# Late input projection: weight blocks held stationary, 416 token rows moving, value columns last

### What does this kernel compute?

```
def _mix_prompt(x, w_in, w_out, sinks, lb, hg_norm_w):
    rq, rk, rv, rg, hq, hf, hi, hgt, sq, sk, sv = _project(x, w_in)   # (rows x 1024) @ (1024 x 2560)
    ...   # retention, HGRN2 and sliding-window heads, in chunks of 128 tokens
    m = _merge(o_r, rg, o_h, hgt, o_s, hg_norm_w, w_out, x.dtype)     # output projection
...
for l in range(DEPTH):
    m, a, b, c, d = _mix_prompt(xp, w_in[l], w_out[l], ...)
    xp = _post_block(xp, m, ln_mix_g[l], ln_mix_b[l], w_up[l], w_down[l], ln_ffn_g[l], ln_ffn_b[l])
```

### What does the change do?

In each layer the late projection has 20 units instead of 40: ten groups of 256 columns by two blocks of 128. The weight block is stationary and the 416 token rows of tiles 5 to 8 move. The product comes out with columns on partitions. ScalarE copies it to `l_flat`, TensorE transposes it in four pieces into the same PSUM bank in the middle of the next unit, and ScalarE copies the transposed rows to `l_out` in two copies; two DMAs store them. The groups are taken in the order `LATE_COLS`, with the two value groups last, and tile 5's front columns are loaded at the end of step 3. The low part of group 3 moves from VectorE to GpSimd, and in the steps ScalarE's work for place "c" stands behind its copies of the probabilities.

```diff
+LATE_AT = EARLY * P
+LATE_W = TOK - LATE_AT
+LATE_T = TILES - 1 - EARLY
+LATE_COLS = (0, 2, 3, 4, 6, 7, 8, 9, 1, 5)
+LATE_FRONT = LATE * (GROUPS_B - 2) - 1
-PLACES = {(-1, "p"): 3, (-1, "q"): 2, (0, "a1"): 3, (0, "a2"): 2, (0, "c"): 2, (0, "d"): 2, (0, "e"): 1}
-PLACES |= {(s, x): n for s in (1, 2, 3) for x, n in (("a1", 2), ("a2", 2), ("c", 2), ("d", 1))}
-PLACES |= {(4, "a1"): 2, (4, "c"): 2}
+PLACES = {(-1, "p"): 2, (-1, "q"): 1, (0, "a1"): 2, (0, "a2"): 1, (0, "c"): 1, (0, "e"): 1}
+PLACES |= {(s, x): 1 for s in (1, 2, 3, 4) for x in ("a1", "a2", "c")}
-LOW_DVE = (1, 2, 3)
+LOW_DVE = (1, 2)
...
             def late_unit(l, v):
...
                 for k in range(KT):
-                    last = three(ps[0:rows, 6 + v % 2, 0:GROUP_B], u_hi[:, k, tok], u_lo[:, k, tok],
-                                 hi[:, k, :], lo[:, k, :], k == 0, k == KT - 1)
+                    if k == KT // 2 and v:
+                        late_turn(l, v - 1)
+                    last = three(ps[:, 6 + v % 2, 0:LATE_W], hi[:, k, cols], lo[:, k, cols],
+                                 u_hi[:, k, tok], u_lo[:, k, tok], k == 0, k == KT - 1)
                 last.then_inc(late_ready, 1)
+
+            def late_turn(l, v):
+
+                pe.wait_ge(late_flat, UNITS_B * l + v + 1)
+                for i in range(LATE_T + 1):
+                    rows = P if i < LATE_T else ROWS_S
+                    last = transpose(ps[0:rows, 6 + v % 2, i * P:i * P + P], l_flat[:, i * P:i * P + rows], P)
+                last.then_inc(late_turned, 1)
...
-                copy(l_out[n % 3][0:rows, :], ps[0:rows, 6 + v % 2, 0:GROUP_B]).then_inc(late_free, 1)
+            def flatten_late(l, v):
+                n = UNITS_B * l + v
+                act.wait_ge(late_ready, n + 1)
+                copy(l_flat[:], ps[:, 6 + v % 2, 0:LATE_W]).then_inc(late_flat, 1)
+
+            def rows_late(l, v):
+
+                n, w = UNITS_B * l + v, LATE_T * P
+                act.wait_ge(late_turned, n + 1)
+                if n >= 2:
+                    act.wait_ge(l_stored[n % 2], late_stored(n - 2))
+                copy(l_out[n % 2][:, 0:w], ps[:, 6 + v % 2, 0:w])
+                copy(l_out[n % 2][0:ROWS_S, w:w + P], ps[0:ROWS_S, 6 + v % 2, w:w + P]).then_inc(late_free, 1)
...
                     for v in late:
-                        store_late(l, v)
-                        if v in HIGH_AT and place != "d":
+                        if v:
+                            rows_late(l, v - 1)
+                        flatten_late(l, v)
+                        if v in HIGH_AT and (place != "c" or step == 0):
                             split_late(l, HIGH_AT[v])
...
                         window_norm(f, "B")
-                        if step < 4:
-                            dense(step, "c")
                         window_weights(f)
                         if g:
                             gates_sigmoid(g)
+                        if step < 5:
+                            dense(step, "c")
...
+                    if s == 3:
+                        rows_stored(LATE_FRONT)
+                        next_h(5)
...
-                    if g and step != 4:
+                    if g:
                         rotate(g)
                     if f:
-                        for G in LOW_BEFORE.get(step, ())[1:]:
+                        for G in LOW_THEN.get(step, ()):
                             split_late(l, G)
                         levels(f, h)
-
-                        if step == 4:
-                            rotate(g)
```

More of the change, by code:

```diff
@@ L40 @@
 GROUPS_B = COLS // GROUP_B
-LATE = TILES - EARLY
+LATE = GROUP_B // P
+LATE_AT = EARLY * P
+LATE_W = TOK - LATE_AT
+LATE_T = TILES - 1 - EARLY
 UNITS_B = LATE * GROUPS_B
+LATE_COLS = (0, 2, 3, 4, 6, 7, 8, 9, 1, 5)
+LATE_FRONT = LATE * (GROUPS_B - 2) - 1
 RQ, RK, RG, HQ, HF, HGT, SQ, SK, SV = 0, 128, 256, 512, 768, 1024, 1280, 1792, 1920
@@ L180 @@
 assert sum(PLACES.values()) == UNITS_B + KT
-LOW_BEFORE = {1: (4, 5), 2: (6, 7), 3: (8,)}
-LOW_AFTER = {3: (9,)}
-HIGH_AT = {LATE * (G - 1) + 1 - (G == 8): G for G in range(2, GROUPS_B)}
-LOW_DVE = (1, 2, 3)
+LOW_BEFORE = {1: (4,), 2: (6,), 4: (9,)}
+LOW_THEN = {0: (3,), 1: (5,), 2: (7,), 3: (8,)}
+LOW_AFTER = {}
+HIGH_AT = {LATE * (G - 1): G for G in range(2, GROUPS_B)}
+LOW_DVE = (1, 2)
 SILU_LATE = (4, 5, 6)
@@ L461, in build @@
         wl_raw = [place(f"wl_raw{i}", [P, KT, GROUP_B], F32, D0 + at)[0] for i, at in enumerate((8192, 16384))]
-        l_out = [place(f"l_out{i}", [P, GROUP_B], F32, D0 + 32768 + 1024 * i)[0] for i in range(3)]
+        l_flat = place("l_flat", [P, LATE_W], F32, D0 + 32768)[0]
+        l_out = [place(f"l_out{i}", [P, 4 * P], F32, X0 + 127008 + 2048 * i)[0] for i in range(2)]
         at = D0 + 16384
@@ L599, in build @@
         late_ready = sem("late_ready")
+        late_flat = sem("late_flat")
+        late_turned = sem("late_turned")
         late_free = sem("late_free")
-        l_stored = [sem(f"l_stored{i}") for i in range(3)]
+        l_stored = [sem(f"l_stored{i}") for i in range(2)]
         wo_in = [sem(f"wo_in{i}") for i in range(2)]
@@ L757, in stored, with late_block @@
             return 16 * (v // NHO + 1)
-        def late_tile(v):
-            return v // LATE, EARLY + v % LATE
+        def late_block(v):
+            return v // LATE, v % LATE
         def late_stored(n):
-            return 16 * (n // 3 + 1)
+            return 32 * (n // 2 + 1)
         def up_no(l, b, f, c):
@@ L887, in load_late @@
                     sp.wait_ge(wi_lo_done, GROUPS * (l + 1))
-                sp.dma_start(wl_raw[G % 2][:], A["w_in"][l, :, G * GROUP_B:(G + 1) * GROUP_B]
+                at = LATE_COLS[G] * GROUP_B
+                sp.dma_start(wl_raw[G % 2][:], A["w_in"][l, :, at:at + GROUP_B]
                              .rearrange("(k p) c -> p k c", p=P)).then_inc(wl_in[G % 2], 16)
             def store_late(l, v):
-                (G, t), n = late_tile(v), UNITS_B * l + v
+                (G, b), n = late_block(v), UNITS_B * l + v
+                at = LATE_COLS[G] * GROUP_B + b * P
                 sp.wait_ge(late_free, n + 1)
-                sp.dma_start(A["hscr"][t * P:t * P + tile_rows(t), G * GROUP_B:(G + 1) * GROUP_B],
-                             l_out[n % 3][0:tile_rows(t), :]).then_inc(l_stored[n % 3], 16)
+                sp.dma_start(A["hscr"][LATE_AT:SEQ, at:at + P].rearrange("(i p) c -> p i c", p=P),
+                             l_out[n % 2][:, 0:LATE_T * P].rearrange("p (i c) -> p i c", i=LATE_T)).then_inc(l_stored[n % 2], 16)
+                sp.dma_start(A["hscr"][SEQ:TOK, at:at + P], l_out[n % 2][0:ROWS_S, LATE_T * P:LATE_T * P + P])\
+                    .then_inc(l_stored[n % 2], 16)
             def mixer_constants(l):
@@ L1130, in dense, with rows_stored @@
                     for v in late:
-                        store_late(l, v)
                         if v % LATE == LATE - 1 and v // LATE + 2 < GROUPS_B:
                             load_late(l, v // LATE + 2)
+                        if v:
+                            store_late(l, v - 1)
                     for unit in out:
                         load_wo(l, unit + 2)
[L1137 to L1149, removed]
+                def rows_stored(v):
+                    n = UNITS_B * l + v
+                    for m in range(n - 1, n + 1):
+                        sp.wait_ge(l_stored[m % 2], late_stored(m))
                 def step(s):
@@ L1154, in step @@
                     dense(s, "a1")
-                    if s == 4:
-                        first_late_rows()
                     dense(s, "a2")
                     if s == 4:
+                        dense(s, "c")
+                        load_wo(l, 0)
+                        load_wo(l, 1)
+                        store_late(l, UNITS_B - 1)
+                        rows_stored(UNITS_B - 1)
                         next_v(5)
-                        dense(s, "c")
-                        late_rows()
                     if s != 3 and s + 2 < TILES:
@@ L1438, in late_unit @@
             def late_unit(l, v):
[L1439 to L1442, removed]
+                (G, b), n = late_block(v), UNITS_B * l + v
+                cols, tok = slice(b * P, b * P + P), slice(LATE_AT, TOK)
+                if b == 0:
                     pe.wait_ge(wl_hi_done, GROUPS_B * l + G + 1)
@@ L1790, in mix_step @@
                     dense(step, "e")
+                    if step == 4:
+                        late_turn(l, UNITS_B - 1)
                     if h:
@@ L2107, in split_late @@
                 copy(wl_hi[G % 2][:], wl_raw[G % 2][:]).then_inc(wl_hi_done, 1)
-            def store_late(l, v):
-                (G, t), n = late_tile(v), UNITS_B * l + v
-                rows = tile_rows(t)
+            def flatten_late(l, v):
+                n = UNITS_B * l + v
                 act.wait_ge(late_ready, n + 1)
-                if n >= 3:
-                    act.wait_ge(l_stored[n % 3], late_stored(n - 3))
```

(15 more changed lines are left out.)

### What did one profiled run look like?

One profiled execution on the slowest core, in us unless ns is written; L12 is line 12 of the kernel. 1 busy time (PEld: TensorE's weight loads), 2 busy tenths in 40 slices (PEclk: granted clock), 3 DMA queues, 4 the chain that ended last, 5 costly groups with the idle time before them and its releaser, 6 DMA issues. The chain is left out here.

```text
span 2548.1 us, 45931 instructions
## 1 busy us (share of the span) xinstructions
PE 2429.4 (95%) x18822; PEld 2311.2 (91%) x18822; DVE 1629.9 (64%) x2556; ACT 983.4 (39%) x1779; POOL 1095.6 (43%) x1014
## 2 busy tenths in 40 slices
PE   8999988899999999999999999887999999999998
PEld 8998876688999999999999988766989999999997
DVE  3126778646855566878741367785488555677777
ACT  3226556433322223333432365564442222333333
POOL 0026767621455553344200277576315555534350
PEclk9999999889999999999999999998999999999999
DMA  5443222272233368567543523231722333865765
GB/s 183 155 150 111 94 75 79 68 201 89 76 111 102 101 229 292 177 250 270 195 154 135 166 92 96 73 95 53 219 80 77 103 110 114 290 241 190 283 230 173
DMA packets 290881, 381.08 MB, mean 150 GB/s; under 512 B 29296, under 2 KB 206768, under 8 KB 290640
## 3 DMA queue, kind: packets, MB, share of 16 engines
q1 hardware_dynamic: 290672, 378.14, 44.9%
HBM read 302.46 MB, written 77.66 MB: 149 GB/s over the span
## 5 line engine op out<-in xcount | busy, mean ns | idle before, releaser
L1356 PE MATMUL ps<-hid_hi,wd_hi 128*128 128x272 f32 (+1 forms) x1536 | 438.6, 286 | 6.8 <-DVE hid_lo L3174 6.8
L1358 PE MATMUL ps<-hid_hi,wd_lo 128*128 128x272 f32 (+1 forms) x1536 | 438.6, 286 | 0.0
L1357 PE MATMUL ps<-hid_lo,wd_hi 128*128 128x272 f32 (+1 forms) x1536 | 438.0, 285 | 0.0
L1356 PEld LDWEIGHTS ps<-hid_hi,wd_hi 128*128 128x128 f32 x1536 | 290.3, 189 | 7.4 <-issue 7.3
L1358 PEld LDWEIGHTS ps<-hid_hi,wd_lo 128*128 128x128 f32 x1536 | 290.5, 189 | 0.0
L1357 PEld LDWEIGHTS ps<-hid_lo,wd_hi 128*128 128x128 f32 x1536 | 289.8, 189 | 0.0
L3557 POOL TENSOR_TENSOR wd_lo<-wd_raw,wd_hi 128x2048 fp32r<-128x2048 f32 x38 | 181.1, 4767 | 239.7 <-ACT wd_hi L2376 239.7
L3551 POOL TENSOR_TENSOR wq_lo_S<-ws,wq_hi_S 128x512 fp32r<-128x512 f32 x104 | 194.2, 1876 | 115.8 <-ACT wq_hi_S L2439 115.8
L3529 POOL TENSOR_TENSOR wl_lo<-wl_raw,wl_hi 128x2048 fp32r<-128x2048 f32 x14 | 66.2, 4728 | 385.0 <-ACT wl_hi L2107 385.0
L1357 PE MATMUL ps<-wi_lo,u_hi 128*128 128x320 f32 x600 | 186.0, 310 | 0.0
L1358 PE MATMUL ps<-wi_hi,u_lo 128*128 128x320 f32 x600 | 185.3, 309 | 0.0
(11 more groups left out here) (373 smaller groups left out, 7487.9 us busy)
## 6 DMA issues: line engine op xcount, KB each, us to landing
wd_raw<-in_w_down SPq DMA_DIRECT2D x54, 1024.0 KB, 5.4
hid_raw<-hidscr SPq DMA_DIRECT2D x48, 1056.0 KB, 7.7
wq_raw<-in_w_up SPq DMA_DIRECT2D x26, 1024.0 KB, 5.9
wl_raw<-in_w_in SPq DMA_DIRECT2D x20, 1024.0 KB, 5.2
wi_raw<-in_w_in SPq DMA_DIRECT2D x15, 1280.0 KB, 6.7
hidscr<-h SPq DMA_DIRECT2D x32, 544.0 KB, 8.0
t_keep<-hidscr SPq DMA_DIRECT2D x16, 1056.0 KB, 12.3
hidscr<-h SPq DMA_DIRECT2D x32, 512.0 KB, 7.1
```

The lines of the kernel that those rows point to most:

```text
L1356: nc.tensor.matmul(out, a_hi, b_hi, start=start, stop=False, skip_group_check=shared)
L1357: nc.tensor.matmul(out, a_hi, b_lo, start=False, stop=False, skip_group_check=shared)
L1358: return nc.tensor.matmul(out, a_lo, b_hi, start=False, stop=stop, skip_group_check=shared)
```

### How fast was the old version?

| what | value |
|---|---|
| median of 3 runs | 2546.12 us (2541.11 to 2546.34) |
| profiled execution | 2550.04 us, span 2548.1 us |
| TensorE busy in the span | 2429.4 us (95%) |
| VectorE, ScalarE, GpSimd busy | 64%, 39%, 43% |
| mean granted clock | 0.983 |
| late units, first and last matmul of layer 0 | 160.1 and 353.5 us |
| ScalarE copy of a late block to `l_out` (L2115) | 80 times, median 372 ns |
| GpSimd low part of a late group (L3529) | 14 times, median 4572 ns |
| VectorE low part of a late group (L2723) | 6 times, median 2294 ns |

### Did it help?

The edit hardly moved the run time (-0.47%).

| what | before | after |
|---|---|---|
| median | 2546.12 us | 2534.99 us (2532.12 to 2535.93, 5 runs) |
| ratio to before | | 0.9953 (95% interval 0.9942 to 0.9964) |
| profiled execution | 2550.04 us, span 2548.1 us | 2534.99 us, span 2533.0 us |
| TensorE busy in the span | 2429.4 us | 2407.5 us |
| VectorE, ScalarE, GpSimd busy | 64%, 39%, 43% | 64%, 39%, 44% |

The change made the kernel faster: the median fell by 11.1 us, and the ratio is 0.9953. The forecast was 28 us. The time is at the upper end of the forecast range, and the gain is less than half of the one expected.

A forecast was written before the change was run, and what follows sets the result against it. TensorE was taken to bound the stretch with the late units: 13 us a layer saved there, less 3 us for waits, plus 4 us in step 5, gives 14 us a layer, 28 us in all, to 2518 us (range 2502 to 2535 us).

The forecast's parts named there:

- The matmuls: Late projection of a layer: 960 matmuls of 115 ns (110 us) become 480 of 184 ns (88 us), 22 us less.
- The transposes: Late units on TensorE: the 80 transposes of a layer, at 0.87 us for eight, give back 8.7 us.
- What is lost to waits: In the shortened steps VectorE's load and the hand-overs begin to bite, so 3 us a layer is taken off.
- ScalarE in slack: Late units: ScalarE's three copies a unit instead of two of 372 ns, some 9 us a layer, fit in slack.
- Step 5: Step 5's stretch, 38.3 us, loses most of its excess as TensorE's 3.5 us wait for rotated keys goes: 4 us a layer.
- The way to the other side: Late transposes each wait for a queued ScalarE copy, 1.3 us on 40 units, 52 us: 2570 us; slower with 0.07.

### Why was the prediction right in its direction and wrong in its size?

**What the outcome comes from.** The kernel became 11.1 us faster (2546.1 to 2535.0 us, ratio 0.9953). In the trace the part of a layer from its first late matmul to the end of step 7 lost 7.3 us in layer 0 (302.3 to 295.0 us) and 7.2 us in layer 1 (301.6 to 294.5 us). Of these, 4.7 us lie in the steps that hold the projection units and 2.4 to 2.5 us in step 5. The two layers together are 14.5 us, more than the 11.1 us of the medians, since the profiled execution of the old kernel took 2550.0 us, 3.9 us above its median. The new units are worth so little because, up to the end of step 4, TensorE's busy time fell by 12.3 us but its idle time rose by 7.6 us. The main cause of the shortfall is this rise, and the largest part of it (4.3 us) is the wait for the transposed probabilities: fewer and longer units leave less to cover ScalarE's hand-overs with.

**The matmuls: right.** The prediction took 115 ns for a matmul of 256 columns and 184 ns for 416, 22 us saved in a layer. In the traces the median distance from one late matmul's start to the next's is 117.5 ns before and 189 ns after: 960 x 117.5 ns less 480 x 189 ns is 22.1 us. (Its own two figures, 115 ns at 256 and 230 ns at 512 columns, interpolate to 187 ns, not 184 ns, and give 20.6 us. The 115 ns were a little short because a count over 7 us also holds the matmuls that run across its ends.) The Trainium skill, "TensorE: Matmul & The Clock Gate", section "Back-to-back issue gap", gives N/2.4 + 2.5 ns at the full clock for the isolated gap, 109 and 176 ns here, by which an estimate of the saving is 20.4 us. The trace's gaps are 8 and 13 ns longer, and the savings differ by 1.7 us.

**The transposes: right.** The prediction took 109 ns for a transpose, 8.7 us a layer. In the trace the four transposes of a unit and the matmul behind them add 437 ns to it, 109 ns for each transpose, 8.7 us a layer. Together the prediction had TensorE's work down by 13 us; its busy time fell by 12.3 us.

**What is lost to waits: the step that failed.** The prediction took off 3 us a layer because VectorE's load and the hand-overs "begin to bite". TensorE's idle time up to the end of step 4 rose by 7.6 us in layer 0, from 9.8 to 17.4 us, and by 8.8 us in layer 1. So of what was taken from TensorE there well under half counted, where the prediction said nearly all. The term was read from the mean load of the engines, not from what stands between two hand-overs. In the old kernel one unit of 2.8 us stood in place d, between the transposes of the probabilities and the window's output, and hid ScalarE's copies of them. The new kernel has none there, and TensorE waits 1.2 us for them in each of the steps 0 to 3, 4.7 us in all instead of 0.4 us. With that unit moved ahead of the scores in steps 1 to 3 of the old kernel, and the work left the same, this wait rose from 0.4 to 5.6 us in a layer (1.8 us of it for the copy of a weight block that also came to light) and the kernel took 2553.0 instead of 2545.3 us. The rest is 2.9 us more waiting for the normalized probabilities and 2.0 us for PSUM at the fifth unit. The first grows as TensorE's work ahead of it shrinks: with three of four new transposes left out it rose in every step, from 6.4 to 8.9 us in all. But about half of its growth, 1.5 us, lies in step 2, where a VectorE operation that took 0.2 us in the old kernel lasted 3.7 us, while GpSimd made the low part of a late group; no run tested this part. The run with three of four new transposes left out also shows that TensorE's time no longer counts whole: of 13.3 us left out the kernel won 7.8 us, and in the traces the stretches up to step 4 of both layers lost only 3.5 us.

**ScalarE in slack: right.** Its busy time rose by 6.8 us up to the end of step 4. With its block copies cut to a fraction, 30 us in two layers, the kernel won 4.7 us (2530.3 us), and TensorE's two waits for the probabilities were unchanged (6.7 and 4.7 us instead of 6.4 and 4.7 us). For the waits it is the order in which ScalarE serves TensorE that counts: with its block work ahead of the copies of the transposed probabilities, the wait for these was 10.2 instead of 4.7 us. The time was still only 2537.0 us, ratio 0.9965 against 0.9953. Step 5 got 3.2 us shorter in that run, which pays for a part. Each layer was still nearly 5 us longer in the trace, and the rest of the trace, where the programs are the same, was 6.7 us shorter; why is not shown.

**Two banks for three visits.** The wait of 2.0 us at the fifth unit is for ScalarE to free one of the two PSUM banks, which a unit now holds until its transposed rows are copied out. The Trainium skill, "Perfetto Trace Analysis", section "Matmuls", says that independent groups of matmuls should go round different PSUM banks, so that emptying one overlaps the next. The trace shows what it costs where emptying is late: with a new unit put close behind the one that covers the probabilities, this wait became 12.8 us in a layer and the kernel took 2577.6 us, a part of that by a lower granted clock (0.93 instead of 0.99 up to the end of step 4).

**Step 5: shorter as predicted, but for another reason.** The prediction gave 4 us a layer for the rotated keys coming in their usual place. The stretch lost 2.4 us (38.3 to 36.0 us between the window's outputs in layer 0, 38.2 to 35.6 us in layer 1), and not for that reason. With the new order alone in the old kernel the wait of 3.5 us for the rotated keys went, the one for the transposed keys grew from 1.3 to 5.5 us, and the stretch stayed at 38.6 us; the time was 2544.5 us, ratio 0.9991 with 1 in its interval. What holds step 5 is the load of the first output weight blocks, issued only when the last late units are stored: ScalarE stood 6.0 us before it in the old kernel and its copies of the keys stood behind. The changed kernel issues it earlier, and ScalarE still waits 3.1 us. With the order and an early load, and the old projection units, the stretch took 33.3 us and the kernel 2534.2 us, ratio 0.9951 (0.9934 to 0.9968). So the same gain is to be had without the new units. Whether the two would add up is open: the changed kernel with its load issued still earlier, and nothing else, wasn't run. Where the load came earlier in it, as a side effect of ScalarE's block work put first, step 5 took 32.8 us.

**What stays open.** That early-load kernel ran at a mean granted clock of 0.9875 over its runs, the changed one at 0.9828, the old one at 0.984. Within the runs of all kernels but one a clock lower by 0.001 goes with about 0.8 to 2.1 us more. Some microseconds between these two kernels may therefore be the clock's: from the first late matmul to the end of step 7 the changed kernel is ahead in the trace, by 1.8 us in layer 0 and 3.6 us in layer 1. Why the clocks differ was not tested. In step 5 of layer 0 ScalarE waits for the load in seven of the kernels; six of them have a granted clock of 0.91 to 0.96 there, and one, with ScalarE's block copies cut, has 1.00. The two kernels without that wait have 1.00 too. The parts of the program that no run changed, all that lies outside the two stretches from the first late matmul to the end of step 7, differ between the traces by up to 7.4 us in all, so differences of a few microseconds between two kernels can't be given to the steps by their times alone.

**The way to the other side.** The prediction's worst case, transposes waiting for ScalarE's flat copy, cost 0.5 us in a layer, not 26 us. Half a unit, 2.3 us, stands between the matmuls that the copy waits for and its use, and the copy takes 0.5 us. The one wait is at the last unit, which has no other behind it.

### What carries over to other kernels?

When filler is made cheaper, list each hand-over that it covered and what will stand there afterwards; the saving is the engine's time less the waits that come to light, and mean loads of the other engines don't show those. A filler unit that needs another engine in its middle can't be placed as freely as one that needs it only at its end. Where a stretch starts late, look for all waits that end near its start: removing one of two that run side by side gives nothing.

### What did the runs show of the hardware?

- Four float32 transposes in the middle of 416-column matmuls cost 437 ns, 109 ns each. Their recorded starts mislead: they lie 108, 108, 109 and 28 ns before the next start, and the matmul behind them has a slot of 273 ns instead of 189 ns. With one transpose left the two are 27 and 271 ns, and the cost is 0.11 us, so no price of switching shows.
- Late weight loads of 128 columns took 188 ns, those of 32 columns 108 ns, and yet matmuls of 256 columns that each had such a load started 117.5 ns apart.
- A VectorE operation on 128 x 4 elements that took 0.2 us in one step lasted 3.7 us in the next, from 267.1 us on, while a GpSimd operation on 128 x 2048 elements ran from 266.2 to 270.8 us.
- The mean granted clock of a kernel differed with small changes: one load issued earlier went with 0.9875 instead of 0.9838 over the runs, and repeated runs of one kernel lay up to 14.6 us apart (2541.1 to 2555.7 us), mostly along with their clock.
